# The last two output products of a two-layer decoder step: 512 prompt columns in one matmul, the 32 sample tokens by column tiles

## The chip, the cores and the metric

The kernel runs on one core of a Trainium2 chip. The metric is the device time of one execution in microseconds (us), lower is better; a comparison takes the median of several executions. Five engines work side by side in one core: PE (TensorE, matmuls into PSUM), DVE (VectorE), ACT (ScalarE), POOL (GpSimd, here it issues DMAs) and SP (SyncE, it issues the loads of the weights). They meet only in semaphores.

## The reference

One inference step of two layers, for a prompt of 512 tokens and a sample group of 8 x 4 = 32 tokens that share all weights. The part that matters here is the end of the odd layer (retention):

```python
o = rms_norm(o, ret_g).astype(x.dtype).reshape(b, length, W_C) * jax.nn.silu(g)
return x + gate * (o @ w_out), s_new.astype(state_dtype)
```

`w_out` is 4096 x 2048. The 4096 rows of the contraction are done in two halves of 2048, so there are two products of 2048 x 2048 with 544 tokens each: product 1 (called stage w = 1 below) and product 2 (w = 2), whose result is added to that of product 1. A third product of this kind, w = 0, ends the even layer and is not changed.

## The kernel before

Everything is float32 in memory. A large product is done by splitting each operand into a high part that the float32r format holds exactly and the rest: weights into `W_hi` and `W_lo`, activations into `act_hi` and `act_lo`. Three float32r matmuls per tile, hi*hi, hi*lo and lo*hi, add up to the float32 result.

Tokens lie along the columns, 512 of the prompt and 32 of the samples, 544 in all. They don't fit one PSUM bank of 512 columns, so a product row (128 output features) is computed in two halves of 272 tokens, one PSUM bank each (`product`, `product_half`, L1546): 2 halves x 16 tiles k of the contraction x 3 = 96 matmuls of 128x272. A stage has 16 such rows; the rows of a stage are numbered 0 to 15 here.

For each row, SP loads a block of 128 columns of the weights into one of two slots `W_raw` (1 MB, L269) once the low part of the block two before is made. ACT makes `W_hi` (L607) when PE has left the row before the last, DVE makes `W_lo` (L1018). PE waits for semaphore `lo`. When a half is done PE counts `half`, DVE gates the half and adds the residual (L1392 for 272 columns, L1394 for 240, L1395 and L1398 for the 32 sample tokens) and counts `ev`, which frees the bank. In stage 1 POOL stores the row to DRAM and loads the next residual. In stage 2 PE transposes the finished row (L1528, five transposes in the middle of the first half of the next row), ACT copies it out (L892, L893) and POOL stores it.

A stage begins with the split of the activations: ACT `act_hi` (L935) and DVE `act_lo` (L1365), 16 tiles of 128x544; the first row's matmuls wait for each tile. In stage 1 three more things lie beside rows 0 and 1: the squares and the norm of the last retention head (`squares` on ACT L944 and L949, `head_squares` on DVE L1426 and L1429, `head_norm` on PE L1556 between rows 0 and 1, `head_rstd` on ACT, `gates` on DVE). After row 5 of stage 1 POOL stores the last four mixed tiles and reloads 4.4 MB of them for stage 2 (`reload`, L463).

The order of the work is written out by hand; each engine runs its own list. The lines that the steps of the prediction touch in PE's list are these:

```python
for a, (w, x) in enumerate(((WH, AH), (WH, AL), (WL, AH))):
    last = mm(PJ[:, c, 0:HALF], w[:, par, k], x[:, k, c * HALF:(c + 1) * HALF],
              start=(k == 0 and a == 0), stop=(k == KT - 1 and a == 2))
```

Of the kernel before, what the change touches and what calls it, by code (L numbers as in the profile page):

```python
# [7 lines left out]
ALU = mybir.AluOpType  # L8
ACT = mybir.ActivationFunctionType
AX = mybir.AxisListType.X  # L10
F32 = mybir.dt.float32
# [83 lines left out]
def build(nc, I, O, C):  # L95
    ctx = ExitStack()
    with ctx:
# [40 lines left out]
        def dram(name, shape):  # L138
# [60 lines left out]
        qi = u(6608, 2, NS)  # L199
        CST = u(6672, 2, 512)  # L200
        r3 = u(7696, T)
        SB = u(0, 4, 2, 512, base=U2)
        qk_flat = R3[:, 0:4, :].rearrange("p a b -> p (a b)")

# [20 lines left out]
                 "c_km c_up c_upv c_ms c_rb c_gate c_mst c_ssq c_pst m_hi pool_passed act_passed ad_rows ad_sel b_free c_mfree c_pfree ost_free ")  # L225
        s = {}
        for n in names.split():
            s[n] = sem(n)
# [33 lines left out]

        @block.sync
        def _(sp):
            def load(n, par, src, cols=128):
# [61 lines left out]
            def out_product(base, w):  # L327
                with sp.Fori(0, KT // 2) as m:
                    for j in range(2):
                        load(m * 2 + (base + j), (base + j) % 2, w[:, :, ds(m * 256 + 128 * j, 128)])  # L330
# [7 lines left out]
            out_product(N_WA, woo[:, 0:KT, :])  # L338
            out_product(N_WB, woo[:, KT:2 * KT, :])


        @block.gpsimd
# [248 lines left out]
        def _(act):  # L591
# [295 lines left out]
            def out_product(w, base):  # L887
                def rows_out(r, j):

                    act.wait_ge(s["wtp"], r + 3)  # L890
                    act.wait_ge(s["ost_free"], r + 1)
                    A(ost[:, j, 0:4].rearrange("p a b -> p (a b)"), X[:, j, :], ACT.Copy).then_inc(s["wotp"], 1)  # L892
                    A(ost[0:NS, j, 4], X[0:NS, 2 + j, 0:128], ACT.Copy).then_inc(s["wotp"], 1)  # L893

                def tiles(m, first=False, last=False):
                    for j in range(2):
                        if not (last and j == 1) and not (w == 0 and first and j == 0):
                            split_hi(m * 2 + (base + j + 1), (base + j + 1) % 2)
# [12 lines left out]

                tiles(0, first=True)
                with act.Fori(1, KT // 2 - 1) as m:
                    tiles(m)
                tiles(KT // 2 - 1, last=(w == 2))
                if w == 2:
                    rows_out(KT - 1, 1)

            def split_mixed(w):
                for k in range(KT):  # L920
                    if w > 0:
                        act.wait_ge(raw[k // 4], 16 * w)
# [12 lines left out]
                    A(AH[:, k], rel8[:, k - 8] if w == 1 and k >= 8 else R3[:, k], ACT.Copy).then_inc(s["m_hi"], 1)  # L935

            split_mixed(0)
            out_product(0, N_W0)
# [70 lines left out]
        def _(dve):  # L1009
# [338 lines left out]
            def split_mixed(w):  # L1348
                for k in range(KT):
                    if w == 0 and k == 0:  # L1350
                        link(V.memset(wsum, 0.0))
                    if w == 0 and k == 5:
                        gla_squares(HB - 1)
                        gla_masks(HB - 1, 1)
                    if w == 0 and k == 8:
                        gla_masks(HB - 1, 2)
                    if w == 0 and k == 10:
                        gla_masks(HB - 1, 3)
                    if w == 0 and k == 11:
# [5 lines left out]
                    TT(AL[:, k], rel8[:, k - 8] if w == 1 and k >= 8 else R3[:, k], AH[:, k].bitcast(F32), ALU.subtract).then_inc(s["nl"], 1)  # L1365

            def out_product(w, base, l):

# [3 lines left out]
                def tiles(m, first=False, last=False):  # L1372
                    for j in range(2):
# [17 lines left out]
                        dve.wait_ge(s["half"], n * 2 + 1)  # L1391
                        STT(y[:, 0:HALF], PJ[:, 0, 0:HALF], eps[:, 6:7], resb[:, j, 0:HALF], ALU.mult, ALU.add).then_inc(s["ev"], 1)  # L1392
                        dve.wait_ge(s["half"], n * 2 + 2)
                        link(STT(y[:, HALF:SEQ], PJ[:, 1, 0:SEQ - HALF], eps[:, 6:7], resb[:, j, HALF:SEQ], ALU.mult, ALU.add))  # L1394
                        TT(smp.rearrange("p (b t) -> p b t", t=NQ), PJ[:, 1, SEQ - HALF:HALF].rearrange("p (b t) -> p b t", t=NQ),  # L1395
                           gs.unsqueeze(2).to_broadcast([128, NB, NQ]), ALU.mult).then_inc(s["ev"], 1)
                        dve.wait_ge(s["ev"], n * 2 + 2)
                        TT(y[:, SEQ:T], smp, resb[:, j, SEQ:T], ALU.add).then_inc(s["wy"], 1)  # L1398
# [6 lines left out]
                        if w == 0 and first and j == 0:  # L1405
                            for g in range(4):
                                gla_state_updates(HB - 1, g)

                tiles(0, first=True)
                with dve.Fori(1, KT // 2 - 1) as m:  # L1410
# [113 lines left out]
        def _(pe):  # L1524
# [372 lines left out]
            def product_by_tiles(n, par, ready, beside):  # L1897
# [3 lines left out]
                for k in range(KT):  # L1901
# [7 lines left out]
                    if k in beside:  # L1909
                        beside[k]()  # L1910

            def out_product(w, base, ready):
                p0, p1 = base % 2, (base + 1) % 2
                def beside(r, j):

                    return [lambda: transposed(r, j)] + [lambda: None] * 3 if w == 2 else ()

                if w == 0:
                    product_by_tiles(base, p0, ready, {1: lambda: gla_sample_outputs(HB - 1),
                                                       4: lambda: gla_state_products(HB - 1, 0),  # L1920
                                                       6: lambda: gla_row_sums(HB - 1),
                                                       7: lambda: gla_state_products(HB - 1, 1),
                                                       9: lambda: gla_state_products(HB - 1, 2),
                                                       12: lambda: gla_state_products(HB - 1, 3)})
                else:
                    product(base, p0, ready=ready)
                if w == 1:
                    head_norm(HC - 1)
                product(base + 1, p1, between=beside(0, 0))
                for m in range(1, KT // 2):  # L1930
                    product(m * 2 + base, p0, between=beside(m * 2 - 1, 1))
                    product(m * 2 + (base + 1), p1, between=beside(m * 2, 0))
                if w == 2:
                    transposed(KT - 1, 1)

            out_product(0, N_W0, KT)
            pe.wait_ge(s["wssq"], KT)
# [97 lines left out]
            out_product(1, N_WA, 3 * KT)  # L2035
            pe.sem_inc(s["wtp"], 2)
            out_product(2, N_WB, 4 * KT)


# [22 lines left out]
```

## Time and profile before

| | us |
|---|---|
| median of 3 runs | 3037.97 (3037.62 to 3044.56) |
| the profiled execution | 3048.14, its span 3046.3 |
| PE busy | 2922.5 (96% of the span) |
| chain that ended last, PE's share | 92%, of it 73% L1546 |
| stage 1, PE's rows | from 2627.95 to 2826.4 |
| stage 2, PE's rows | from 2828.15 to 3033.2 |

The profiled execution is 10.2 us above the median of the runs. The profile page gives busy times per engine and groups of instructions by line; the trace gives every instruction with its start, and between which times PE's granted clock stood at 1.00 (2.4 GHz) or 0.50 (1.2 GHz). Where a row stands for several records in line ("x2"), the distance from its start to the start of the next row, divided by the count, is the pace.

### The profile page before, as it was taken

Reading aid. Unit: us, or ns where it says so; the run is one execution under the profiler, and the core shown is the slowest. Engines: PE = TensorE matmul, PEld = TensorE weight load, DVE = VectorE, ACT = ScalarE, POOL = GpSimd, SP = SyncE. Lnnn points to the kernel's source line nnn. Section 1 sums busy time; section 2 is a strip of 40 time slices with the busy share of each in tenths; the row PEclk is TensorE's granted clock in tenths of the full one; section 3 lists DMA queues with packets and bytes.
Section 4 is the critical chain, followed back from the end, with each engine's and each line's share of the span. In section 5 each row is a group of like instructions: output and inputs, shape, how many; then the busy total and the mean of one; then the engine's idle time right before and its main releaser. Section 6 shows DMA issues by size and latency. Waiting matters only on the chain.

```text
span 3046.3 us, 53096 instructions
## 1 busy us (share of the span) xinstructions
PE 2922.5 (96%) x22444; PEld 2708.8 (89%) x22444; DVE 1092.7 (36%) x1560; ACT 879.8 (29%) x1261; POOL 238.5 (8%) x381
## 2 busy tenths in 40 slices
PE   5799999999998998999999999999999999899998
PEld 3589998999998997999898998989899898899998
DVE  4334442233234334334342343424333333423322
ACT  3154543333323223222222221322222222311221
POOL 1020000000000000010100101001010100110111
PEclk8799998999999997999999999999999999999999
DMA  9964434666673443253442525344353443564442
GB/s 322 316 204 118 121 102 119 188 180 196 182 209 102 138 128 95 73 180 99 137 133 89 177 77 179 97 131 147 85 172 98 139 137 97 186 210 135 124 128 65
DMA packets 525812, 442.85 MB, mean 145 GB/s; under 512 B 12255, under 2 KB 492021, under 8 KB 525056
## 3 DMA queue, kind: packets, MB, share of 16 engines
q1 hardware_dynamic: 485664, 300.30, 34.3%
q0 software_dynamic: 39808, 139.43, 13.0%
q8 instruction: 177, 2.90, 0.4%
q14 instruction: 19, 0.16, 0.0%
q10 hardware_dynamic: 144, 0.07, 0.0%
HBM read 370.36 MB, written 72.51 MB: 145 GB/s over the span
## 4 chain that ended last, share of the span: by engine, by line
PE 92%; DMA 5%; DVE 1%; ACT 1%; issue 0%; POOL 0%; SPq 0%; ACTq 0%; DVEq 0%; POOLq 0%
PE PJ L1546 73%; DMA W_raw<-in_ada_w_even 3%; PE X L2012 2%; PE X L1528 2%; PE AD L1563 2%; PE X L2006 2%; PE X L1979 1%; PE X L1963 1%; PE X L1954 1%; PE X L1556 1%; PE X L1563 1%; PE X L1701 1%; DMA W_raw<-in_w_in_even 1%; PE X L1787 1%; PE X L1686 1%; DMA work<-in_x_prompt 0%
## 5 line engine op out<-in xcount | busy, mean ns | idle before, releaser
L1546 PE MATMUL PJ<-act_hi,W_hi 128*128 128x272 f32 x5888 | 1730.3, 294 | 28.2 <-DVE act_lo L1113 15.4
L1546 PE MATMUL PJ<-act_lo,W_hi 128*128 128x272 f32 x5888 | 1705.6, 290 | 0.0
L1546 PE MATMUL PJ<-act_hi,W_lo 128*128 128x272 f32 x5888 | 1703.9, 289 | 0.0
L1546 PEld LDWEIGHTS PJ<-act_hi,W_hi 128*128 128x128 f32 x5888 | 1118.5, 190 | 78.1 <-issue 59.0
L1546 PEld LDWEIGHTS PJ<-act_lo,W_hi 128*128 128x128 f32 x5888 | 1119.1, 190 | 2.9
L1546 PEld LDWEIGHTS PJ<-act_hi,W_lo 128*128 128x128 f32 x5888 | 1116.7, 190 | 0.0
L1018 DVE TENSOR_TENSOR W_lo<-W_raw,W_hi 128x2048 fp32r<-128x2048 f32 x185 | 423.8, 2291 | 632.9 <-ACT W_hi L607 626.5
L607 ACT ACTIVATE W_hi<-W_raw 128x2048 fp32r<-128x2048 f32 x185 | 353.0, 1908 | 272.5 <-PE PJ L1546 255.0
L611 ACT ACTIVATE tiles<-PJ 128x272 f32<-128x272 f32 (+1 forms) x224 | 88.9, 397 | 1062.0 <-PE PJ L1546 1061.8
L1446 DVE SCALAR_TENSOR_TENSOR W_raw<-W_raw,work,X 128x512 f32<-128x512 f32 x128 | 90.0, 745 | 143.6 <-PE X L1963 143.6
L1563 PE MATMUL AD<-W_raw,cs 128*32 128x256 f32 x1280 | 83.9, 406 | 17.6 <-DMA W_raw<-in_ada_w_even 13.2
L1563 PEld LDWEIGHTS AD<-W_raw,cs 128*32 128x32 f32 x1280 | 39.9, 115 | 49.1 <-issue 23.6
L611 ACT ACTIVATE work<-PJ 128x272 f32<-128x272 f32 x50 | 19.8, 397 | 197.9 <-PE PJ L1546 194.5
L1394 DVE SCALAR_TENSOR_TENSOR work<-PJ,eps,work 128x240 f32<-128x240 f32 x32 | 15.0, 468 | 164.9 <-PE PJ L1546 164.9
L528 POOL DMA_DIRECT2D out<-W_raw x64 | 46.5, 727 | 349.1 <-DVE W_raw L1446 344.9
L2012 PEld LDWEIGHTS X<-tiles,work 128*128 128x128 f32 x256 | 46.1, 190 | 30.0 <-issue 19.2
L2012 PE MATMUL X<-tiles,work 128*128 128x512 f32 (+3 forms) x256 | 71.7, 433 | 0.0
L543 POOL DMA_DIRECT2D out<-work x16 | 8.7, 543 | 673.9 <-DVE work L1505 673.9
L469 POOL DMA_DIRECT2D work<-resid x46 | 25.0, 544 | 404.7 <-DVE work L1398 244.8
L2006 PE MATMUL X<-work 128*128 128x512 f32 x128 | 56.2, 592 | 0.0
L1483 DVE TENSOR_TENSOR tiles<-X,work 128x512 f32<-128x512 f32 (+3 forms) x32 | 15.7, 491 | 104.6 <-PE AD L1528 103.8
L909 ACT ACTIVATE work<-tiles 128x544 f32 (+1 forms) x16 | 10.5, 659 | 135.6 <-DVE tiles L1398 135.6
(345 smaller groups left out, 2161.8 us busy)
## 6 DMA issues: line engine op xcount, KB each, us to landing
W_raw<-in_w_in_odd SPq DMA_DIRECT2D x96, 1024.0 KB, 5.8
W_raw<-in_ada_w_even SPq DMA_DIRECT2D x24, 2048.0 KB, 9.4
W_raw<-in_ada_w_odd SPq DMA_DIRECT2D x24, 2048.0 KB, 8.5
W_raw<-in_w_in_even SPq DMA_DIRECT2D x40, 1024.0 KB, 11.1
W_raw<-in_state_ret POOLq DMA_DIRECT2D x64, 512.0 KB, 6.6
out<-W_raw POOLq DMA_DIRECT2D x64, 512.0 KB, 3.2
W_raw<-in_w_out_odd SPq DMA_DIRECT2D x32, 1024.0 KB, 6.1
W_raw<-in_w_out_even SPq DMA_DIRECT2D x16, 1024.0 KB, 6.0
```

The lines of the kernel that those rows point to most:

```text
L528: pool.dma_start(O[9][0][b, ds(h, 1)].rearrange("h (k p) e -> p (h k) e", p=128), SB[:, b % 4]).then_inc(sst[b % 4], 16)
L607: A(WH[:, par], first_raw if isinstance(n, int) and n < 2 else slot[par], ACT.Copy).then_inc(s["hi"], 1)
L611: return A(dst, PJ[:, c, 0:HALF], func).then_inc(s["ev"], 1)
L1018: TT(WL[:, par], raw_w, WH[:, par].bitcast(F32), ALU.subtract).then_inc(s["lo"], 1)
L1446: STT(SB[:, b % 4, kk], SB[:, b % 4, kk], RT[:, T + NS + NB + 4:T + NS + NB + 5], X[:, kk, :], ALU.mult, ALU.add).then_inc(s["c_upv"], 1)
L1528: return nc.tensor.transpose(out, in_, ident[0:rows, 0:rows])
L1546: last = mm(PJ[:, c, 0:HALF], w[:, par, k], x[:, k, c * HALF:(c + 1) * HALF], start=(k == 0 and a == 0), stop=(k == KT - 1 and a == 2))
L1556: last = mm(X[:, banks[c], 0:HALF], lhs, src[:, c * HALF:(c + 1) * HALF], start=True, stop=True)
L1563: last = mm(bank[g:g + 32, 0:256], cs[:, 9 * k:9 * k + 32], w[:, k], start=(k < 4), stop=(k >= KT - 4), tile_position=(0, g))
L1686: last = mm(out, vtok[:, b, 64 * kv:64 * kv + 64], PT[:, b, 1], start=(b == 0), stop=True)
L2006: last = mm(X[:, kk, :], KTK[:, t, 128 * kk:128 * kk + 128], CT[:, t], start=(t == 0), stop=(t == 3))
L2012: last = mm(X[:, 2 + e % 2, 128 * t:SEQ], CT[:, t, 128 * e:128 * e + 128], RAT[:, RAOFF[t]:RAOFF[t] + SEQ - 128 * t], start=(t == 0), stop ...
```

## The change

In stages 1 and 2 the prompt and the sample tokens are parted. The 512 prompt columns of a row are one matmul of 128x512 per tile and part, 16 x 3 = 48, into one whole bank (row r uses bank r mod 2). The 32 sample tokens are no longer a part of it: their activations are copied as plain float32 to `asmp`, and each tile of 32 columns becomes the stationary operand while 128 columns of the raw float32 weights move (`sample_rows`, L1948). Four such matmuls have four column positions of the array, their outputs stand in 32 rows each of one bank; 16 make a row. ACT copies the four partial sums out (L908), and one more matmul with a selection matrix adds them and turns them to features by tokens (`sample_columns`, L1954). `sample_rows` of row r stands ahead of tile 4 of that row (tile 15 for row 0, tile 8 for row 1), `sample_columns` ahead of tile 9 (for row 0: ahead of tile 2 of row 1; for row 1: tile 12). As the raw weights are now read by PE, the load of a block has to wait until `sample_rows` of the block two before has passed.

```diff
             def load(n, par, src, cols=128, rows=False):
...
+                if rows:
+                    sp.wait_ge(s["half"], n * 2 - 3)
                 sp.dma_start(slot[par][:, :, 0:cols], src).then_inc(wld[par], 16)
...
                         if not (last and j == 1) and not (w == 0 and first and j == 0):
                             split_hi(m * 2 + (base + j + 1), (base + j + 1) % 2)
+                        if w > 0:
+                            act.wait_ge(s["half"], m * 4 + (2 * base + 2 * j + 1))
+                            A(sums, PS, ACT.Copy).then_inc(s["t_copy"], 1)
...
+                    TT(AL[:, k, cols], rel8[:, k - 8, cols] if w == 1 and k >= 8 else R3[:, k, cols],
+                       AH[:, k, cols].bitcast(F32), ALU.subtract).then_inc(s["nl"], 1)
+                    if w > 0 and k % 4 == 3:
...
+                        V.tensor_copy(asmp[:, k - 3:k + 1], rows).then_inc(s["nls"], 1)
...
+                            dve.wait_ge(s["t_done"], m * 2 + (KT * (w - 1) + j + 1))
...
+                            dve.wait_ge(s["half"], n * 2 + 2)
+                            STT(y[:, 0:SEQ], PJ[:, (base + j) % 2, 0:SEQ], eps[:, 6:7], resb[:, j, 0:SEQ], ALU.mult, ALU.add)\
+                                .then_inc(s["ev"], 1)
...
+            def sample_rows(n, par):
+
+                pe.wait_ge(s["ev"], n * 2)
+                for k in range(KT):
+                    g = 32 * (k % 4)
+                    last = mm(PS[g:g + 32], asmp[:, k], slot[par][:, k], start=(k < 4), stop=(k >= KT - 4), tile_position=(0, g))
+                last.then_inc(s["half"], 1)
+
+            def sample_columns(at):
+
+                pe.wait_ge(s["t_copy"], at)
+                mm(PT32, sums, sel[:, :], start=True, stop=True).then_inc(s["t_done"], 1)
+
+            def prompt_product(n, par, w, ready=None, beside={}):
...
+                    for a, (wt, x) in enumerate(((WH, AH), (WH, AL), (WL, AH))):
+                        last = mm(PJ[:, par, 0:SEQ], wt[:, par, k], x[:, k, 0:SEQ],
+                                  start=(k == 0 and a == 0), stop=(k == KT - 1 and a == 2))
+                last.then_inc(s["half"], 1)
+
+            def wide_out_product(w, base, ready):
...
+                prompt_product(base, par[0], w, ready, {KT - 1: first_rows})
+                if w == 1:
+                    head_norm(HC - 1)
+                prompt_product(base + 1, par[1], w, None, {2: lambda: sample_columns(at + 1), 8: second_rows,
+                                                           12: lambda: sample_columns(at + 2)})
+                for r in range(2, KT):
...
+                    prompt_product(base + r, par[r % 2], w, None, {4: rows, 9: lambda: sample_columns(at + r + 1)})
```

How this moves PE's list, in a row of stage 2 of the changed kernel, from tile 3 to tile 4. `W_raw` is the slot of raw weights, the operand `work` holds `asmp`, and `ident` marks the transposes of the finished row:

```order
L1966 MATMUL PJ<-act_hi,W_hi 128x512
L1966 MATMUL PJ<-act_lo,W_hi 128x512
L1966 MATMUL PJ<-act_hi,W_lo 128x512
L1948 MATMUL X<-W_raw,work 32x128 [waits ev]
L1948 MATMUL X<-W_raw,work 32x128 x15
L1559 MATMUL X<-ident,work 128x128 [waits wotp,wy]
L1559 MATMUL X<-ident,work 128x128 x3
L1559 MATMUL X<-ident,work 32x128
L1966 MATMUL PJ<-act_hi,W_hi 128x512
```

Before, only the transposes parted the 96 narrow matmuls of a row; now 16 matmuls in another tiling of the array stand ahead of them, and in stage 1, where nothing parted them, these 16 stand alone.

ACT's list at the start of stage 1, before. `W_hi` is the block of row 1, L944 and L949 are the squares of the last head:

```order
L935 ACTIVATE act_hi<-work 128x544 [waits half,mixed_loaded3] x4
L607 ACTIVATE W_hi<-W_raw 128x2048 [waits half,w_loaded0]
L944 ACTIVATE tiles<-AD 128x4x32 [waits c_os]
L949 ACTIVATE work<-tiles 128x544 [waits c_oe]
L949 ACTIVATE work<-tiles 128x544
L949 ACTIVATE work<-tiles 128x544 [waits c_ssq] x2
L607 ACTIVATE W_hi<-W_raw 128x2048 [waits half,w_loaded1]
```

and of the change:

```order
L946 ACTIVATE act_hi<-work 128x512 [waits half,mixed_loaded3] x4
L614 ACTIVATE W_hi<-W_raw 128x2048 [waits half,w_loaded0]
L908 ACTIVATE work<-X 128x128 [waits half]
L955 ACTIVATE tiles<-AD 128x4x32 [waits c_os]
L960 ACTIVATE work<-tiles 128x544 [waits c_oe]
L960 ACTIVATE work<-tiles 128x544
L960 ACTIVATE work<-tiles 128x544 [waits c_ssq] x2
L614 ACTIVATE W_hi<-W_raw 128x2048 [waits half,w_loaded1]
L908 ACTIVATE work<-X 128x128 [waits half]
```

The copy of the partial sums (L908), which waits for `sample_rows` of row 0, now stands ahead of the squares.

SP's list of the change in the loop over the rows of stage 1. `lo` counts low parts made by DVE, `half` is counted by PE:

```order
L273 ISA [waits lo]
L274 ISA [waits half]
L274 DMA W_raw<-in_w_out_odd 128x16x128
L273 ISA [waits lo]
L274 ISA [waits half]
L274 DMA W_raw<-in_w_out_odd 128x16x128
```

The waits for `half` are new; before, a load stood behind `lo` alone.

## Rows read from the trace of the kernel before

**Rows 1.** The page: the chain that ended last, by engine, the costliest group, and one of ACT.

```profile
PE 92%; DMA 5%; DVE 1%; ACT 1%; issue 0%; POOL 0%; SPq 0%; ACTq 0%; DVEq 0%; POOLq 0%
...
L1546 PE MATMUL PJ<-act_hi,W_hi 128*128 128x272 f32 x5888 | 1730.3, 294 | 28.2 <-DVE act_lo L1113 15.4
...
L607 ACT ACTIVATE W_hi<-W_raw 128x2048 fp32r<-128x2048 f32 x185 | 353.0, 1908 | 272.5 <-PE PJ L1546 255.0
```

**Rows 2.** Stretches, L1546 alone: rows 1 to 15 of stage 1, then of stage 2.

```profile
2645.50:2826.30 180.80, 180.79 (x1440) 180.65 (x1440) 1.00 0.56 165
2844.06:3033.20 189.14, 184.62 (x1442) 181.46 (x1440) 1.00 0.39 112
```

**Rows 3.** PE in order of time: two float32r matmuls of 512 columns. Columns: start, us, instruction.

```profile
2574.72 0.64 PE L1963 MATMUL X<-row_stacks 96*128 96x512 f32 x2
2575.19 0.29 PE L1546 MATMUL PJ<-act_hi,W_hi 128*128 128x272 f32 x1
```

**Rows 4.** The page: float32 matmuls of 512 columns, two records each, one after another.

```profile
L2006 PE MATMUL X<-work 128*128 128x512 f32 x128 | 56.2, 592 | 0.0
```

**Rows 5.** PE in order of time: column tiles with 512 columns moving, four side by side.

```profile
1692.85 0.29 PE L1546 MATMUL PJ<-act_hi,W_lo 128*128 128x272 f32 x1
1693.06 1.92 PE L1954 MATMUL X<-W_raw,tiles 128*32 128x512 f32 x16
1694.92 0.39 PE L1546 MATMUL PJ<-act_hi,W_hi 128*128 128x272 f32 x1
```

**Rows 6.** PE in order of time: column tiles with 256 columns moving, 16 matmuls.

```profile
902.26 1.93 PE L1563 MATMUL AD<-W_raw,cs 128*32 128x256 f32 x32
904.13 0.39 PE L1546 MATMUL PJ<-act_hi,W_hi 128*128 128x272 f32 x1
```

**Rows 7.** PE in order of time: four records of a selection matmul in full width.

```profile
737.58 0.61 PE L1571 MATMUL AD<-sel,tiles 128*128 128x9 f32 x4
738.05 0.37 PE L1546 MATMUL PJ<-act_hi,W_hi 128*128 128x272 f32 x1
```

**Rows 8.** PE in order of time, stage 2: the transposes within a row.

```profile
2859.69 0.71 PE L1528 MATMUL X<-ident,work 128*128 128x128 f32 x5
2860.16 0.37 PE L1546 MATMUL PJ<-act_hi,W_hi 128*128 128x272 f32 x1
```

**Rows 9.** Stretches of all engines: PE from stage 1 on, then an idle time and after.

```profile
2627.90:2633.60 5.70, 5.65 (x25) 5.57 (x25) 5.25 (x9) 4.58 (x9) 0.00 (x0) 0.50 1.02 392
516.00:520.20 4.20, 0.00 (x0) 0.00 (x0) 2.22 (x9) 2.76 (x7) 0.00 (x0) 1.00 0.00 0
520.90:524.20 3.30, 3.30 (x31) 1.67 (x20) 3.02 (x2) 1.09 (x2) 0.00 (x0) 0.50 0.02 5
...
2828.20:2838.00 9.80, 9.80 (x48) 6.68 (x49) 9.80 (x16) 8.98 (x15) 1.39 (x3) 1.00 0.25 86
```

**Rows 10.** DVE in order of time, start of stage 1.

```profile
2641.27 0.44 DVE L1426 COPY work<-work 128x544 f32<-128x544 f32 x1
2641.81 2.39 DVE L1429 TENSOR_TENSOR work<-work 128x544 f32<-128x544 f32 x3
```

**Rows 11.** ACT in order of time, start of stage 1.

```profile
2638.93 0.25 ACT L944 ACTIVATE tiles<-AD 128x128 f32<-128x128 f32 x1
```

**Rows 12.** PE in order of time: the sum of the squares, then row 1.

```profile
2644.79 1.08 PE L1556 MATMUL X<-work,ones 128*128 128x272 f32 x4
2645.51 0.49 PE L1546 MATMUL PJ<-act_hi,W_hi 128*128 128x272 f32 x1
```

**Rows 13.** POOL in order of time: the reload of the mixed tiles.

```profile
2719.14 2.99 POOL L463 DMA_DIRECT2D tiles<-mixed_odd  x4 [8.00 <-DMA mixed_odd<-tiles]
```

**Rows 14.** Loads of W_raw issued from 2712 to 2725: issue, and time to landing.

```profile
L269 SPq DMA_DIRECT2D W_raw<-in_w_out_odd x1: 373/373/373, 2722.6 to 2722.6; - x1
...
DMA to landing us min/median/max: 18.9/18.9/18.9
```

**Rows 15.** DVE in order of time, start of stage 2.

```profile
2827.28 10.25 DVE L1365 TENSOR_TENSOR act_lo<-tiles,act_hi 128x544 fp32r<-128x544 f32 x16
```

More of the change, by code:

```diff
@@ L201, in build @@
         r3 = u(7696, T)
+        sums = u(8240, 128)
+        PS, PT32 = X[:, 4, 0:128], X[:, 4, 128:128 + NS]
+        asmp = u(4928, KT, NS)
         SB = u(0, 4, 2, 512, base=U2)
@@ L264, in _, with load @@
         def _(sp):
-            def load(n, par, src, cols=128):
+            def load(n, par, src, cols=128, rows=False):
                 if not isinstance(n, int) or n >= 2:
                     sp.wait_ge(s["lo"], n - 1)
+                if rows:
+                    sp.wait_ge(s["half"], n * 2 - 3)
                 sp.dma_start(slot[par][:, :, 0:cols], src).then_inc(wld[par], 16)
@@ L325, in _, with out_product @@
                     ada_pair(h * 6 + (24 + j), ao, h * 1536 + 256 * j)
-            def out_product(base, w):
-                with sp.Fori(0, KT // 2) as m:
+            def out_product(base, w, start=0, rows=False):
+                for j in range(2 * start):
+                    load(base + j, (base + j) % 2, w[:, :, 128 * j:128 * j + 128])
+                with sp.Fori(start, KT // 2) as m:
                     for j in range(2):
-                        load(m * 2 + (base + j), (base + j) % 2, w[:, :, ds(m * 256 + 128 * j, 128)])
+                        load(m * 2 + (base + j), (base + j) % 2, w[:, :, ds(m * 256 + 128 * j, 128)], rows=rows)
             out_product(N_W0, woe)
@@ L934, in split_mixed @@
                             act.wait_ge(s["b_gate"], 2 * HB - 1 + k - (KT - 2))
-                    A(AH[:, k], rel8[:, k - 8] if w == 1 and k >= 8 else R3[:, k], ACT.Copy).then_inc(s["m_hi"], 1)
+                    cols = slice(0, T if w == 0 else SEQ)
+                    A(AH[:, k, cols], rel8[:, k - 8, cols] if w == 1 and k >= 8 else R3[:, k, cols], ACT.Copy).then_inc(s["m_hi"], 1)
             split_mixed(0)
@@ L1364, in split_mixed @@
                     dve.wait_ge(s["m_hi"], KT * w + k + 1)
-                    TT(AL[:, k], rel8[:, k - 8] if w == 1 and k >= 8 else R3[:, k], AH[:, k].bitcast(F32), ALU.subtract).then_inc(s["nl"], 1)
+                    cols = slice(0, T if w == 0 else SEQ)
+                    TT(AL[:, k, cols], rel8[:, k - 8, cols] if w == 1 and k >= 8 else R3[:, k, cols],
+                       AH[:, k, cols].bitcast(F32), ALU.subtract).then_inc(s["nl"], 1)
+                    if w > 0 and k % 4 == 3:
+                        rows = rel8[:, k - 11:k - 7, SEQ:T] if w == 1 and k >= 8 else R3[:, k - 3:k + 1, SEQ:T]
+                        V.tensor_copy(asmp[:, k - 3:k + 1], rows).then_inc(s["nls"], 1)
             def out_product(w, base, l):
@@ new lines, in prompt_product @@
+            def prompt_product(n, par, w, ready=None, beside={}):
+                pe.wait_ge(s["lo"], n + 1)
+                pe.wait_ge(s["ev"], n * 2 - (0 if ready is not None else 2))
+                for k in range(KT):
+                    if ready is not None:
+                        pe.wait_ge(s["nl"], ready + k + 1)
+                    if k in beside:
+                        beside[k]()
+                    for a, (wt, x) in enumerate(((WH, AH), (WH, AL), (WL, AH))):
+                        last = mm(PJ[:, par, 0:SEQ], wt[:, par, k], x[:, k, 0:SEQ],
+                                  start=(k == 0 and a == 0), stop=(k == KT - 1 and a == 2))
+                last.then_inc(s["half"], 1)
@@ new lines, in wide_out_product, with first_rows, second_rows, rows @@
+            def wide_out_product(w, base, ready):
+                par = (base % 2, (base + 1) % 2)
+                at = KT * (w - 1)
+                def first_rows():
+                    pe.wait_ge(s["nls"], 4 * w + 1)
+                    sample_rows(base, par[0])
+                def second_rows():
+                    if w == 2:
+                        transposed(0, 0)
+                    sample_rows(base + 1, par[1])
+                prompt_product(base, par[0], w, ready, {KT - 1: first_rows})
[4 more added lines that the diff above has]
+                for r in range(2, KT):
+                    def rows():
+                        sample_rows(base + r, par[r % 2])
+                        if w == 2:
+                            transposed(r - 1, (r - 1) % 2)
+                    prompt_product(base + r, par[r % 2], w, None, {4: rows, 9: lambda: sample_columns(at + r + 1)})
+                if w == 2:
+                    transposed(KT - 1, 1)
@@ L1912, in out_product @@
             def out_product(w, base, ready):
                 p0, p1 = base % 2, (base + 1) % 2
[L1914 to L1934, printed above, removed]
+                product_by_tiles(base, p0, ready, {1: lambda: gla_sample_outputs(HB - 1),
+                                                   4: lambda: gla_state_products(HB - 1, 0),
+                                                   6: lambda: gla_row_sums(HB - 1),
+                                                   7: lambda: gla_state_products(HB - 1, 1),
+                                                   9: lambda: gla_state_products(HB - 1, 2),
+                                                   12: lambda: gla_state_products(HB - 1, 3)})
@@ L1936, in _ @@
+                for r in range(1, KT):
+                    product(base + r, (p0, p1)[r % 2])
             out_product(0, N_W0, KT)
```

36 lines of the change are left out of this document (23 added, 13 removed).

## The prediction

> **What bounds the kernel now.** I read the chain that ended last first: PE holds 92% of it, and L1546, the narrow matmuls, is the costliest group [rows 1]. Then the stretches with L1546 alone: in rows 1 to 15 of stage 1 PE issues 1440 matmuls in 180.80 us without a gap, 0.1256 us each, 12.05 us per row; in stage 2 the same 15 rows take 189.14, 12.61 per row, since the transposes part each row [rows 2]. So in both stages every us that a row gains or loses on PE is a us of the kernel, times 15, and DVE, ACT and the loads are late nowhere. Only at the start of each stage is something else late.
>
> **The wide matmuls.** A row loses 96 matmuls of 272 columns and gets 48 of 512. No wide float32r matmul stands in such a stream before; the nearest row is L1963, two of 512 columns in the same format, between narrow ones: 2574.72 to 2575.19 is 0.47 us for two, 0.235 each [rows 3]. It is not what the columns alone would give: the granted clock was 1.00 (2.4 GHz), so 512 columns are 0.2133. The narrow ones show the same ratio, 0.1256 against 272/2.4 = 0.1133, 11% over, and 0.235 is 10% over. So the surplus grows with the columns, and few large matmuls save little of it. I take 0.234: 48 x 0.234 = 11.23 us, 0.82 less than 12.05. The bounds: at the columns alone 10.24; if the surplus of the narrow one (0.0123) were a fixed part of each matmul, 0.2256, 10.83; with 2% more than 0.234, 11.46.
>
> The Trainium skill gives for a warm stream a pace of the columns over 2.4 GHz plus about 2.5 ns (TensorE: Matmul & The Clock Gate, Wait — 56ns, not 53.3ns?), 0.2157 for 512 columns. By that rule a wide row would take 10.35 us. The trace's 0.235 [rows 3] speaks against it for float32r.
>
> **The sample tiles.** Sixteen float32 matmuls with 32 columns stationary and 128 moving. The nearest rows are the same tiling with more columns: 16 matmuls (32 records) with 256 moving take 904.13 - 902.26 = 1.87 us to the next narrow one [rows 6], eight with 512 moving 1.86 [rows 5]. Four side by side cost what one costs: a float32 record of 512 columns takes 56.2/128 = 0.439 alone [rows 4], and the 16 records of [rows 5] make four such times. 128 columns are thus 0.110 a set of four, and the 8 sets with 128 columns fewer give 1.87 - 8 x 0.110 = 0.99. The entry into the tiling costs too: 1693.06 - 1692.85 = 0.21 from the last narrow start, 0.09 more than the stream's pace [rows 5, 2]. Together 1.08. Below, if the sets ran at half of this, 0.6; above, with 0.13 a set if loading the stationary operands can't keep up, 1.3.
>
> **The selection matmul** is in full width: four records take 738.05 - 737.58 = 0.47 [rows 7], two take 0.24.
>
> **A row.** Stage 1: 11.23 + 1.08 + 0.24 = 12.55 against 12.05, 0.50 slower, times 15 = 7.5. Stage 2: the transposes stay, 0.47 from first to next matmul [rows 8] (before, 12.61 - 12.05 = 0.56: the second matmul after them also came late, which a wide one hides): 13.02 against 12.61, 0.41, times 15 = 6.2. Row 1 has two selections, its own and that of row 0, one more per stage: 0.5. Sum 14.2 us slower.
>
> What lies beside PE in a row: the evacuation (one of 512 columns instead of 272 + 240) has a whole row's time, as the banks alternate; ACT's `W_hi` (1.9 us [rows 1]) and its copy fill some 2.2 of 12.5 us. I cost these at nothing. The load is the one with less cover: it starts after the tiles, 12 x 0.234 + 1.08 = 3.9 us into row r - 2, instead of one row earlier.
>
> **The start of stage 1.** The first row waits for `act_hi` and `act_lo`, which come from a DMA; PE starts at about 2627.9 as before. Its clock stands at 0.50 until 2633.6, and 25 narrow matmuls run in these 5.7 us, 0.228 each [rows 9]. Wide ones take 0.427 at that clock, so 13 run; the other 35 at 0.234 take 8.2, the tiles 1.08: the row ends at 2642.9 instead of 2644.79 [rows 12]. But the tiles, ahead of tile 15, end only near 2642.3, and ACT's copy of the sums stands ahead of the squares in its list. Before, the squares were under way by 2638.93 [rows 11] and the last sum on DVE ended at 2641.81 + 2.39 = 2644.20 [rows 10]. Now: copy to 2642.6, `tiles` to 2642.9 (0.25, [rows 11]), first square, some 0.7, to 2643.6, DVE's copy 0.44 and three sums 2.39 [rows 10], 2646.5. PE's sum of the squares, and behind it row 1, wait for this: row 1 starts at 2647.3 instead of 2645.51 [rows 12], 1.8 late, although row 0 was done 1.9 earlier. PE idles 3.4 us. After an idle time of 4.2 us (516.0 to 520.2) the clock stood at 0.50 in 520.9 to 524.2 [rows 9]; the same stretch of 3.4 us at half speed costs 1.7. After the 1.8 us idle ahead of stage 2 it did not fall (1.00 behind it [rows 9]). The new one is nearer to the first: 1.7 more.
>
> **The reload in stage 1.** POOL issues the reload at 2719.14 [rows 13], about 13.2 us after row 6 began (five rows of 12.05 behind 2645.5: 2705.8). The load of weights issued beside it, at 2722.6, took 18.9 us to land [rows 14]; before, nobody waited, since the block was needed two rows later. Now row 9's load leaves 3.9 us into row 7, beside the same reload (0.7 us into row 7), and lands after 18.9: 22.8 - 12.55 = 10.2 us into row 8. ACT waits there with `W_hi` of row 9 at the head of its list (1.9 us [rows 1]), and behind it the copy of row 8's sums, which PE's selection ahead of tile 9 needs at 27 x 0.234 + 1.08 = 7.4. It comes at 12.4: PE idles 5.0 us, and by the clock as above 1.7 more. Sum 6.7.
>
> **The start of stage 2.** Row 0 took 15.9 us (2828.15 to 2844.06): its first half was paced by DVE, 10.25/16 = 0.64 us per tile [rows 15], with 0.38 of matmuls, and the second half followed. Now a tile has 3 x 0.234 = 0.70 of matmuls, PE is never starved, and the row takes 11.23 + 1.08 + 0.1 = 12.4: 3.5 gained. DVE's `W_lo` of row 1 ends near 2840, just ahead of its use. The tail after the last row is the same within 0.1.
>
> **Sum.** 14.2 + 1.8 + 1.7 + 6.7 - 3.5 = 20.9 us slower. The span becomes 3067.2 from 3046.3; the profiled execution of before (3048.14) lies 10.2 above the median of 3037.97, so the median becomes 3059.
>
> **Rivals.**
> A, full pace: in a long stream the wide matmuls run at their columns, 0.2133, and the loads of their operands are hidden. 1536 of them at 0.2133 instead of 0.234 are 31.8 us less: 3027, faster than before by 0.36%. Each ns of pace is worth 1.54 us; at 0.220 the result equals the time before. Against it stand both float32r sizes of the trace; for it, that L1963 comes in pairs beside other work, and a long stream might run cleaner. 0.13. The page of the Trainium skill named above states this rule, with some 2.5 ns more per matmul; by it the time would be 3031.
> B, fixed part: 0.2256 per wide matmul, 12.9 us less: 3046, within 0.3%. 0.12.
> C, the reload is harmless, because the transfer lands some 5 us earlier than the one before did: 3059 - 6.7 = 3052. For it: the time to land is of a single load. 0.17.
> D, the tiles cost more: if four at 128 columns don't run side by side, 32 records of 0.110 are 3.5 us, 2.5 more in 32 rows, 80 us: about 3140. [rows 5, 6] speak against it; a milder form (0.13 a set, or waits in each row) gives 3065 to 3080. 0.08 in all.
> The forecast, both stalls and 0.234: 0.50, its own range 3050 to 3069.
>
> **Chances.** A difference within 0.3% (9 us) is about what a measurement of this kernel can't tell from none. Faster by more: half of A, whose pace may lie a little over its columns, 0.07. Within 0.3% (3029 to 3047): the rest of A, B, and a small part of C, 0.21. Slower: 0.72. The range reaches from between A and B to the milder D: 3038 to 3072.
>
> **What the profile will show.** Right: the pace of L1966 in the stream 0.234, rows of 12.5 in stage 1 and 13.0 in stage 2; L1948 to the next matmul about 1.0; PE idle ahead of L1556's successor some 3.4 us for DVE's sums; ACT waiting for a DMA of `W_raw` once, near row 8, with PE behind it. Wrong: a pace under 0.22, tiles over 1.5 us, or no wait at the selection of row 8.

## The result, and the profile after

| | before | after |
|---|---|---|
| median, 5 runs each | 3037.97 (3037.62 to 3048.99) | 3066.13 (3062.53 to 3071.44) |
| ratio of the runs, 95% interval | | 1.008 (1.0061 to 1.0098) |
| span of the profiled execution | 3046.3 | 3069.6 |
| from PE's first matmul of stage 1 to the end of the span | 418.3 | 443.3 |

The change makes the kernel slower by 0.8%. The last line of the table is the surer measure: ahead of stage 1 both kernels issue the same work, and PE reached stage 1 at 2627.95 before and at 2626.25 after, so the two stages and the tail lost 25.0 us. The two medians are 28.2 us apart.

The page of the changed kernel, the chain that ended last (by engine), the costliest group of the two stages, and the whole of ACT's high parts. They answer to [rows 1]:

```profile
PE 92%; DMA 4%; DVE 2%; ACT 1%; issue 0%; POOL 0%; SPq 0%; ACTq 0%; DVEq 0%; POOLq 0%
...
L614 ACT ACTIVATE W_hi<-W_raw 128x2048 fp32r<-128x2048 f32 x185 | 352.9, 1908 | 247.9 <-PE PJ L1966 185.9
...
L1966 PE MATMUL PJ<-act_hi,W_hi 128*128 128x512 f32 x512 | 210.6, 411 | 12.4 <-DVE act_lo L1377 12.4
```

PE still holds 92% of the chain: the loss is in what PE does, and in a few places where it waits. PE in order of time, around the sample tiles and the selection of row 5 of stage 1 (columns: start, us, instruction). They answer to [rows 3], [rows 5, 6] and [rows 7]:

```profile
2687.67 0.39 PE L1966 MATMUL PJ<-act_lo,W_hi 128*128 128x512 f32 x1
2687.90 0.40 PE L1966 MATMUL PJ<-act_hi,W_lo 128*128 128x512 f32 x1
2688.22 1.08 PE L1948 MATMUL X<-W_raw,work 128*32 128x128 f32 x32
2689.24 0.50 PE L1966 MATMUL PJ<-act_hi,W_hi 128*128 128x512 f32 x1
2689.57 0.40 PE L1966 MATMUL PJ<-act_lo,W_hi 128*128 128x512 f32 x1
...
2692.58 0.39 PE L1966 MATMUL PJ<-act_hi,W_lo 128*128 128x512 f32 x1
2692.81 0.30 PE L1954 MATMUL X<-sel,work 128*128 128x32 f32 x2
2692.95 0.47 PE L1966 MATMUL PJ<-act_hi,W_hi 128*128 128x512 f32 x1
2693.26 0.39 PE L1966 MATMUL PJ<-act_lo,W_hi 128*128 128x512 f32 x1
```

Read the distances of the starts. A wide matmul follows the last one after 0.23; over rows 2 to 6 of stage 1 the mean is 0.2316. The tiles begin 0.32 after the last wide start, 0.09 more than the stream, and last 1.02 until the next wide one. The selection costs 0.14. The first wide matmul behind either holds PE longer than the stream's 0.23: 0.33 behind the tiles, 0.31 behind the selection. Then the same for the transposes of stage 2 behind the tiles, 0.52 to the next wide matmul, which answers to [rows 8]:

```profile
2890.71 0.77 PE L1559 MATMUL X<-ident,work 128*128 128x128 f32 x5
2891.23 0.47 PE L1966 MATMUL PJ<-act_hi,W_hi 128*128 128x512 f32 x1
```

From the trace of each kernel, what a row takes on PE (start of its first matmul to that of the next row; rows without a stall are all alike within 0.04):

| | before | after | difference |
|---|---|---|---|
| stage 1, row 0 | 17.57 | 19.44 | +1.9 |
| stage 1, row 1 | 12.27 | 14.52 | +2.3 |
| stage 1, 12 rows without a stall | 12.03 | 12.55 | +0.52 each |
| stage 1, row 8 | 12.03 | 21.14 | +9.1 |
| stage 1, row 15, with the wait for stage 2 | 13.93 | 14.55 | +0.6 |
| stage 2, row 0 | 15.92 | 13.96 | -2.0 |
| stage 2, row 1 | 12.61 | 13.31 | +0.7 |
| stage 2, rows 2 to 14 | 12.60 | 13.05 | +0.45 each |

Where PE waited: PE in order of time at the end of row 0 of stage 1 and in row 8, with the idle time before an instruction and what ended it; [rows 12] show the first place before.

```profile
2641.03 0.40 PE L1966 MATMUL PJ<-act_hi,W_lo 128*128 128x512 f32 x1
2644.85 1.43 PE L1587 MATMUL X<-work,ones 128*128 128x272 f32 x4 [3.43 <-DVE work L1460]
2645.69 1.01 PE L1966 MATMUL PJ<-act_hi,W_hi 128*128 128x512 f32 x1
...
2742.77 0.40 PE L1966 MATMUL PJ<-act_hi,W_lo 128*128 128x512 f32 x1
2748.66 0.64 PE L1954 MATMUL X<-sel,work 128*128 128x32 f32 x2 [5.49 <-ACT work L908]
```

Both were forecast, with 3.4 us and 5.0 us. What held them is to be read on ACT, at the start of stage 1 and in row 8:

```profile
2635.39 1.91 ACT L614 ACTIVATE W_hi<-W_raw 128x2048 fp32r<-128x2048 f32 x1
2640.60 0.28 ACT L908 ACTIVATE work<-X 128x128 f32<-128x128 f32 x1 [3.31 <-PE X L1948]
2640.78 0.27 ACT L955 ACTIVATE tiles<-AD 128x128 f32<-128x128 f32 x1
2641.08 1.82 ACT L960 ACTIVATE work<-tiles 128x544 f32<-128x544 f32 x3
...
2746.53 1.91 ACT L614 ACTIVATE W_hi<-W_raw 128x2048 fp32r<-128x2048 f32 x1 [19.24 <-DMA W_raw<-in_w_out_odd]
2748.35 0.26 ACT L908 ACTIVATE work<-X 128x128 f32<-128x128 f32 x1
```

In the first place ACT sits 3.31 us ahead of the copy (L908), and the squares (L960) come behind it; in the second it sits 19.24 us ahead of the high part, until the load lands, and the copy that PE's selection needs comes 1.8 us after. The load took 19.3 us to land, against 18.9 before [rows 14].

And the clock, in stretches of the changed kernel. The column with 1.00 or 0.50 is PE's granted clock; the lines with next to no PE time are the idle times, each followed by the stretch behind it. They answer to [rows 9]:

```profile
2644.30:2645.60 1.30, 0.75 (x3) 0.68 (x4) 0.47 (x2) 0.00 (x0) 0.00 (x0) 1.00 1.14 284
2645.70:2649.00 3.30, 3.30 (x11) 2.60 (x9) 0.00 (x0) 1.91 (x1) 0.00 (x0) 0.50 0.03 8
2743.10:2747.90 4.80, 0.07 (x1) 0.00 (x0) 0.00 (x0) 1.37 (x1) 0.00 (x0) 1.00 1.08 283
2748.10:2754.70 6.60, 6.04 (x15) 4.88 (x16) 2.74 (x4) 0.51 (x2) 0.00 (x0) 0.50 0.01 4
2844.60:2846.40 1.80, 0.06 (x1) 0.00 (x0) 1.49 (x3) 1.65 (x4) 0.23 (x1) 1.00 0.00 0
2847.10:2850.30 3.20, 3.20 (x9) 2.55 (x8) 3.20 (x7) 3.20 (x7) 1.07 (x2) 0.50 0.22 87
```

The clock was at 0.50 three times: behind the first wait, behind the second, and at the start of stage 2, behind an idle time of 1.8 us that had not done it before. The stretches shown lie just inside; from edge to edge the trace has 3.4, 6.8 and 3.4 us at 0.50.

### The profile page after: what moved, and what is told of

It reads as the page before. It is cut to its first block, busy times and chain, and to the rows that moved or that the text cites. A ratio compares the mean times of both kernels' runs of the same rounds, so it can differ in the third digit from the quotient of the medians.

```text
span 3069.6 us, 52305 instructions
## 1 busy us (share of the span) xinstructions
PE 2933.8 (96%) x21996; PEld 2640.1 (86%) x21996; DVE 1085.6 (35%) x1536; ACT 888.0 (29%) x1293; POOL 238.9 (8%) x381
## 4 chain that ended last, share of the span: by engine, by line
PE 92%; DMA 4%; DVE 2%; ACT 1%; issue 0%; POOL 0%; SPq 0%; ACTq 0%; DVEq 0%; POOLq 0%
PE PJ L1577 60%; PE PJ L1966 12%; DMA W_raw<-in_ada_w_even 2%; PE X L2084 2%; PE X L1559 2%; PE AD L1594 2%; PE X L2078 2%; PE X L2051 1%; PE X L1948 1%; PE X L2035 1%; PE X L2026 1%; PE X L1587 1%; PE X L1732 1%; PE X L1594 1%; DMA W_raw<-in_w_out_odd 1%; PE X L1818 1%
## 5 line engine op out<-in xcount | busy, mean ns | idle before, releaser
L1577 PE MATMUL PJ<-act_hi,W_hi 128*128 128x272 f32 x4864 | 1428.4, 294 | 15.8 <-DVE act_lo L1124 15.4
L1577 PE MATMUL PJ<-act_lo,W_hi 128*128 128x272 f32 x4864 | 1407.6, 289 | 0.0
L1577 PE MATMUL PJ<-act_hi,W_lo 128*128 128x272 f32 x4864 | 1406.4, 289 | 0.0
L1577 PEld LDWEIGHTS PJ<-act_hi,W_hi 128*128 128x128 f32 x4864 | 922.8, 190 | 60.2 <-issue 46.2
L1577 PEld LDWEIGHTS PJ<-act_lo,W_hi 128*128 128x128 f32 x4864 | 923.3, 190 | 2.9
L1577 PEld LDWEIGHTS PJ<-act_hi,W_lo 128*128 128x128 f32 x4864 | 921.2, 189 | 0.0
L1966 PE MATMUL PJ<-act_hi,W_hi 128*128 128x512 f32 x512 | 210.6, 411 | 12.4 <-DVE act_lo L1377 12.4
L1966 PE MATMUL PJ<-act_hi,W_lo 128*128 128x512 f32 x512 | 204.7, 400 | 0.0
L1966 PE MATMUL PJ<-act_lo,W_hi 128*128 128x512 f32 x512 | 204.5, 399 | 0.0
L1966 PEld LDWEIGHTS PJ<-act_hi,W_hi 128*128 128x128 f32 x512 | 98.4, 192 | 37.1 <-issue 16.5
L1966 PEld LDWEIGHTS PJ<-act_hi,W_lo 128*128 128x128 f32 x512 | 97.8, 191 | 22.6
L1966 PEld LDWEIGHTS PJ<-act_lo,W_hi 128*128 128x128 f32 x512 | 98.5, 192 | 20.4
```

Of the source, the lines that this page charges most:

```text
L1966: last = mm(PJ[:, par, 0:SEQ], wt[:, par, k], x[:, k, 0:SEQ], start=(k == 0 and a == 0), stop=(k == KT - 1 and a == 2))
```

## The experiments

All timed runs are compared with the kernel before, run on the same chip beside them. Its median there was 3044.6 (13 runs, 3037.5 to 3051.1) for the squares ahead, the reload in pieces, the quarter of the tiles and the 384 columns, and 3047.3 (17 runs, 3038.9 to 3054.7) for the other three, so medians are read against that, not against 3037.97, and an edited version is set beside the changed kernel by its ratio (1.008 for the changed kernel). A few us in one place show in the trace and not in the medians: in the traces here PE reached stage 1 between 2624.2 and 2632.7 us, all with the same work ahead of it. I therefore give the time from PE's first matmul of stage 1 to the end of the span as well: 418.3 before, 443.3 changed.

**Squares ahead of the copy.**

```diff
+                        if w == 1 and first and j == 0:
+                            squares(HC - 1)
                         if w > 0:
                             act.wait_ge(s["half"], m * 4 + (2 * base + 2 * j + 1))
                             A(sums, PS, ACT.Copy).then_inc(s["t_copy"], 1)
```

> The changed kernel with one edit: at the start of stage 1 ACT does the squares of the last head before it copies the partial sums of row 0. My theory: in the changed kernel the squares stand behind that copy, which waits for the tiles of row 0, so the sum of the squares on PE comes 3.4 us after row 0 is done, and PE's clock falls to 0.50 for 3.4 us behind the idle time (about 1.8 more). Then this kernel needs, from PE's first wide matmul of stage 1 to the first of row 1, about 17.6 us or less instead of 19.44, row 1 takes 12.7 instead of 14.52 (no fall of the clock), and the whole is about 4 us shorter: near 3062. Rival: DVE itself is late with the sums, because it makes the low part of row 1's weights first (it ends at 2639.6 in the changed kernel's trace); then the start changes by less than 0.5 us.

One execution, 3063.36; from stage 1 on 436.0. Row 0 took 17.26 and row 1 12.96. ACT and DVE at the start of stage 1, and PE at the end of row 0:

```profile
2636.46 0.25 ACT L953 ACTIVATE tiles<-AD 128x128 f32<-128x128 f32 x1
2636.74 1.21 ACT L958 ACTIVATE work<-tiles 128x544 f32<-128x544 f32 x2
2639.27 0.66 ACT L958 ACTIVATE work<-tiles 128x544 f32<-128x544 f32 x1 [1.31 <-DVE work L1455]
```

```profile
2636.59 2.29 DVE L1027 TENSOR_TENSOR W_lo<-W_raw,W_hi 128x2048 fp32r<-128x2048 f32 x1 [0.73 <-ACT W_hi L614]
2638.80 0.44 DVE L1455 COPY work<-work 128x544 f32<-128x544 f32 x1
```

```profile
2641.87 1.15 PE L1585 MATMUL X<-work,ones 128*128 128x272 f32 x4 [1.23 <-DVE work L1458]
2642.66 0.60 PE L1964 MATMUL PJ<-act_hi,W_hi 128*128 128x512 f32 x1
```

Against the start of the stage the squares begin 3.5 us earlier, right behind `W_hi`, and PE's wait shrinks from 3.43 to 1.23. The rival has the rest: the 1.31 on ACT is DVE, which makes the low part of row 1's weights (L1027) ahead of its copy for the sums (L1455). The clock did not fall here. Rows 0 and 1 together gained 3.7 us, as the theory said; in row 8 PE idled 4.75 us instead of 5.49 and the clock was at 0.50 for 3.4 us instead of 6.8, and at the start of stage 2 it did not fall at all, which gave another 2.0 and 1.5 in places that the edit does not touch.

**The reload in four pieces.**

```diff
                     store_mixed(HC - 1)
                     for q in range(4):
                         reload(1, q)
-                with pool.Fori(start, KT // 2 - 1) as m:
-                    steps(m)
+                        steps(start + q)
```

> The changed kernel with one edit: the reload of the mixed tiles in stage 1 is issued in four pieces, one ahead of each pair of rows from row 6 on, instead of all 4.4 MB at once. My theory: the 8.6 us that row 8 lost (21.14 against 12.55) come from one load of weights that took 19.3 us beside the reload, with ACT's high part and, behind it, the copy of row 8's sums waiting for it, and from the clock at 0.50 behind the idle time. Spread, a load has some 1.1 MB beside it and lands in 7 to 11 us, under the 13 to 14 that can be hidden: row 8 takes 12.55, no row over 12.7, and the median is about 8.6 us below the changed kernel's, near 3058. Rival: the load is late because it now waits for the tiles of two rows before, whatever the reload does; then some rows of stage 1 still take over 14 us and the gain is under 3 us.

Median 3065.11 (4 runs), ratio 1.007 (1.0046 to 1.0093); from stage 1 on 433.3. The medians can't tell it from the changed kernel; the trace can: row 8 took 12.55, and no row from 2 to 14 over 12.58. ACT in rows 8 and 9, with the loads that it waited for:

```profile
2733.73 1.92 ACT L617 ACTIVATE W_hi<-W_raw 128x2048 fp32r<-128x2048 f32 x1 [8.55 <-DMA W_raw<-in_w_out_odd]
2737.45 0.28 ACT L911 ACTIVATE work<-X 128x128 f32<-128x128 f32 x1 [1.80 <-PE X L1951]
2747.75 1.91 ACT L617 ACTIVATE W_hi<-W_raw 128x2048 fp32r<-128x2048 f32 x1 [10.03 <-DMA W_raw<-in_w_out_odd]
2750.00 0.28 ACT L911 ACTIVATE work<-X 128x128 f32<-128x128 f32 x1 [0.33 <-PE X L1951]
```

ACT still waits for loads, with a piece of the reload beside each; the first of them, which answers to the one of 19.3 us, landed after 8.6. But the copy (L911) is now released by PE's tiles, not by the high part. The load's later start alone does no harm, so the rival falls: it takes the later start and the reload together. The stage is 10.0 us shorter, 8.6 of it in row 8; the rest is the start of stage 2, where the clock did not fall this time (row 0 took 12.41).

**The copy ahead of the high part.**

```diff
+                        if w > 0 and not first:
+                            act.wait_ge(s["half"], m * 4 + (2 * base + 2 * j + 1))
+                            A(sums, PS, ACT.Copy).then_inc(s["t_copy"], 1)
                         if not (last and j == 1) and not (w == 0 and first and j == 0):
                             split_hi(m * 2 + (base + j + 1), (base + j + 1) % 2)
-                        if w > 0:
+                        if w > 0 and first:
```

> The changed kernel with one edit: from row 2 of each stage on, ACT copies a row's partial sums before it makes the high part of the next row's weights. It parts the two waits of the stall in row 8 of stage 1. My theory: the selection then finds its sums in time (ACT no longer holds them behind the late load), and the late load is felt only where its weights are used: it lands 11.0 us into row 8, high and low part take 4.3 more, so row 9 begins 2.7 us late instead of 5.9, at 15.3 instead of 12.55 after row 8, and the clock falls for less or not at all: row 8 takes 15 to 17 us instead of 21.1. All other rows stay at 12.55 and 13.05. Rival: the order on ACT does not matter and the load alone sets the stall; then row 8 takes 21 us again. A further rival: the high part, which now starts only after the tiles, is late in every row; then rows rise above 12.55.

One execution, 3069.55; from stage 1 on 439.6. Row 8 took 15.62, row 9 14.21 and all others from row 2 on 12.55 and 13.05. ACT in row 8, and PE at the start of row 9:

```profile
2741.47 0.28 ACT L906 ACTIVATE work<-X 128x128 f32<-128x128 f32 x1 [10.47 <-PE X L1951]
2748.76 1.92 ACT L614 ACTIVATE W_hi<-W_raw 128x2048 fp32r<-128x2048 f32 x1 [7.01 <-DMA W_raw<-in_w_out_odd]
```

```profile
2749.76 0.40 PE L1969 MATMUL PJ<-act_hi,W_lo 128*128 128x512 f32 x1
2753.06 0.50 PE L1969 MATMUL PJ<-act_hi,W_hi 128*128 128x512 f32 x1 [2.90 <-DVE W_lo L1032]
```

The same late load, but now PE waits for what the load feeds, the low part of the weights, 2.90 us instead of 5.49. So about half of the idle time in row 8 was the order of ACT's list, the other half the load itself. The clock fell behind this wait too (0.50 for 3.4 us), which is row 9's extra 1.7.

**A quarter of the sample tiles.**

```diff
-                for k in range(KT):
+                for k in range(4):
                     g = 32 * (k % 4)
-                    last = mm(PS[g:g + 32], asmp[:, k], slot[par][:, k], start=(k < 4), stop=(k >= KT - 4), tile_position=(0, g))
+                    last = mm(PS[g:g + 32], asmp[:, k], slot[par][:, k], start=True, stop=True, tile_position=(0, g))
```

> The changed kernel with 4 instead of 16 matmuls for the sample tokens of each row: 12 of the 16 contraction tiles are left out of the sample outputs of stages 1 and 2. My theory: one set of four side by side costs 0.109 us a record pair half, so 8 sets become 2 and each row loses 6 x 0.109 = 0.65 us, over 32 rows 21 us; from the first record to the next wide matmul 0.36 instead of 1.01, rows of stage 1 take 11.9 (under the 12.05 of the kernel before), the median is near 3045. Rival: the price of the tiles is mostly the change of tiling and the waits around it; then the rows stay above 12.3 us and the gain is under 8 us.

Median 3049.94 (10 runs), ratio 1.0015 (1.0002 to 1.0028): by the ratios about 20 us faster than the changed kernel. Rows took 11.89 in stage 1 and 12.39 in stage 2. PE around the tiles:

```profile
2684.29 0.40 PE L1966 MATMUL PJ<-act_hi,W_lo 128*128 128x512 f32 x1
2684.62 0.43 PE L1948 MATMUL X<-W_raw,work 128*32 128x128 f32 x8
2684.97 0.50 PE L1966 MATMUL PJ<-act_hi,W_hi 128*128 128x512 f32 x1
```

0.35 instead of 1.02 with the same 0.33 ahead: the six sets less are 0.67, 0.11 each, as the prediction had from [rows 4]. The rival falls; what does not go with the number of sets is the small part, about 0.3 of 1.2 us (0.09 ahead, 0.35 and 0.10 behind, less two sets of 0.11). Without three quarters of the sample work a row of stage 1 is 0.14 below the row of before, so in a row this work is what stands between the change and a gain. Row 8 still had its stall, and a longer one: 22.5 us, with PE idle for 7.6, since the shorter rows hide less of a load that took 20.8 us here.

**384 columns.**

```diff
-                        last = mm(PJ[:, par, 0:SEQ], wt[:, par, k], x[:, k, 0:SEQ],
+                        last = mm(PJ[:, par, 0:384], wt[:, par, k], x[:, k, 0:384],
```

> The changed kernel with 384 instead of 512 prompt columns in the wide matmuls and in their evacuation: 128 prompt tokens are left out of stages 1 and 2. It measures how the pace of a float32r matmul hangs on its columns. Theory: the surplus over the columns at 2.4 GHz grows with the columns (0.0123 us at 272, 0.0207 at 512): 384 then take 0.1755 to 0.177 us. Rival 1: it is fixed beyond some size, 0.160 + 0.0207 = 0.181. Rival 2: it comes from the loads of the stationary operands that run beside (one per matmul, of the same size always): then it would not have grown from 272 to 512, and 384 would take about 0.172 (0.160 + 0.012). Rows of stage 1 near 9.7 us.

One execution, 2990.23. PE in the stream:

```profile
2683.97 0.34 PE L1966 MATMUL PJ<-act_hi,W_hi 128*128 128x384 f32 x1
...
2685.02 0.34 PE L1966 MATMUL PJ<-act_hi,W_hi 128*128 128x384 f32 x1
```

Six matmuls in 1.05 us, 0.175 each, where the columns at 2.4 GHz are 0.160: 9% over. With 0.1256 for 272 (11% over) and 0.232 for 512 (9% over) the surplus grows with the columns, 0.012, 0.015 and 0.018; both rivals are out (0.181 and 0.172). It does not grow in proportion: the three lie on one line, 0.0055 us for each matmul and 6% over the columns (an estimate from the first and the last, which gives 0.1751 for 384). The stall of row 8 was not there, but rows 2 and 9 took 13.3 us with rows of 9.85 as the rule. There PE's tiles waited 1.85 and 2.38 us for DVE's evacuation of the row before; DVE came late to it, in row 2 behind the gates and in row 9 behind 8.0 us of waiting for a residual.

**Both stalls mended.** The edits of the first two experiments together.

> The changed kernel with both edits: squares ahead of the copy at the start of stage 1, and the reload in four pieces. My theory: all stalls that the change made are gone, 4 + 8.6 us: near 3053 to 3054, and what is left against the kernel before is the rows: 30 x 0.45 = 14 us more, less some 2 at the start of stage 2. It stays slower than before by 0.4 to 0.6%. Rival: the stalls were the whole loss; then it is at or under 3038.

Median 3063.52 (4 runs), ratio 1.0049 (1.003 to 1.0067), 15 us slower than the kernel before; from stage 1 on 429.6, 11.3 above it. Rows 12.55 and 13.05, row 0 of the stages 17.13 and 12.42, and behind the first 6 us of stage 1 the clock was not at 0.50 again before the tail. The stalls were not the whole loss; the rows remain.

**Row 0 by tiles in the kernel before.**

```diff
                 else:
-                    product(base, p0, ready=ready)
+                    product_by_tiles(base, p0, ready, {})
```

> The kernel before with the one part of the change that the account says pays: in row 0 of stages 1 and 2 the 96 narrow matmuls go tile by tile, both halves of a tile before the next tile, as in the product of the even layer; all tokens stay in the narrow matmuls. Theory: row 0 of stage 2 is no longer paced twice, 12.1 us plus 0.6 for the evacuation of both banks at once instead of 15.9, 3.2 gained; at stage 1 the squares on DVE hold the gain to 0.6. Together 3 to 4 us below the kernel before, 0.1%: near 3034.5, at the edge of what can be told; the trace shows row 0 of stage 2 at 12.1 to 12.8. Rival: DVE, which makes the low part of row 1's weights after the activations, is what sets the start of row 1; then nothing is gained.

Median 3043.37 (12 runs), ratio 0.9986 (0.9974 to 0.9998); from stage 1 on 414.8, 3.5 below the kernel before. Row 0 took 17.19 and 12.75 instead of 17.57 and 15.92. DVE and PE at the end of row 0 of stage 2:

```profile
2837.47 2.28 DVE L1018 TENSOR_TENSOR W_lo<-W_raw,W_hi 128x2048 fp32r<-128x2048 f32 x1
...
2840.27 0.50 DVE L1392 SCALAR_TENSOR_TENSOR work<-PJ,eps,work 128x272 f32<-128x272 f32 x1 [0.45 <-PE PJ L1905]
```

```profile
2840.22 0.29 PE L1905 MATMUL PJ<-act_hi,W_lo 128*128 128x272 f32 x1
2840.92 0.36 PE L1546 MATMUL PJ<-act_hi,W_hi 128*128 128x272 f32 x1 [0.41 <-DVE work L1392]
```

`W_lo` is done before PE is; what PE waits for is the evacuation of the bank, 0.41 us. This is the one version here that beats both kernels, by little: its interval ends 0.02% short of no change.

## Why the prediction was right, step by step

**The wide matmul** was the term on which the sign hung. From two matmuls of L1963 [rows 3] it was put at 0.234; the stream runs at 0.2316, so 48 of them are 11.12 us and not 11.23. Rival A, the columns alone, is out, and so is rival B, a fixed surplus (0.2256), though a part of the surplus, some 0.0055 us, is fixed. The figure of the Trainium skill (TensorE: Matmul & The Clock Gate, Wait — 56ns, not 53.3ns?), 0.2157, does not hold for float32r here.

**The sample tiles:** 1.08 forecast, 0.09 + 1.02 + 0.10 = 1.21 measured. The last 0.10, the longer first wide matmul behind them, was left out of the forecast. The quarter of the tiles shows that the sets make up most of it, 0.11 each. Rival D is out.

**The selection:** 0.24 forecast, 0.14 + 0.08 = 0.22 measured, the 0.08 again in the first wide matmul behind it. [Rows 7] were four records of 9 columns, 0.117 each; here the two records start only 0.03 apart. The load of the first one's stationary operand began 0.22 us ahead of it here, beside the wide matmul, and together with it in [rows 7].

**The row** was forecast as 11.23 + 1.08 + 0.24 = 12.55, and by the trace it is 11.12 + 1.21 + 0.22 = 12.55. That it came out exact is luck: a pace put 1% too high paid for the two slow wide matmuls that were left out.

**Rows of stage 2:** +0.41 forecast, +0.45 measured, as the transposes take 0.52 and not 0.47. That a wide matmul hides the lateness behind them is not so: the first one behind the transposes also takes 0.32, but it took as much behind the tiles, so it is not counted twice. All rows of both stages together some +15, forecast 14.2.

**The start of stage 1:** +1.8 forecast for row 0, +1.9 measured, and the clock fell, as forecast, for 1.7 more. The experiment with the squares shows both the cause and that only 2.2 of the 3.4 us are ACT's. The rest is, by the waits in its trace, the order of DVE's list, which the forecast had not counted; no run changed that order.

**The reload:** the place (row 8, selection), the cause and the chain were right; the size was 6.7 forecast, 8.6 measured. The idle time was 5.5 for 5.0, since the load left 0.2 us later in its row than forecast and landed after 19.3 us instead of 18.9; the larger part is the clock, which stayed at 0.50 for 6.8 us and not 3.4. The spread reload shows that it takes the reload, the reordered copy that it takes ACT's order for half of it. Rival C is out.

**The start of stage 2:** -3.5 forecast, -2.0 measured. The step that failed is the clock: from the trace of before the forecast took it that the 1.8 us idle ahead of stage 2 leave it at 1.00, and it fell in this execution (0.50 in 2847.1 to 2850.3) and in the one with the copy ahead, and not in the other seven. With the squares ahead, the spread reload or both, row 0 took 12.41, as the sum had it (12.4). That the same idle time does it in some executions only is shown; what decides it is open.

The sum, 20.9 forecast, was 25.0 in the traces and 18.5 to 29.8 by the interval of the runs. Where the 25.0 went, within 0.3: the rows 15, the start of stage 1 1.9 and the clock there 1.7, row 8 8.6, the start of stage 2 -2.0. Of the 4.1 that the forecast lacked, the clock in row 8 and at the start of stage 2 is 2.9.

## What to carry to other kernels

Price the largest term by the nearest row of the same number format, not by the columns and the clock: 1536 matmuls turn the 0.018 us that each takes over its columns into 28 us, more than the whole loss of 25. When a raw operand gets a second reader, ask in which engine's list the new copy stands and what is behind it, and how late its buffer now starts to be filled; the cover was enough in 31 rows of 32. And an idle time of PE costs its own length plus what the clock takes behind it, which came to between nothing and 3 us here.

## What the runs showed of the hardware

- A float32r matmul in a stream at granted clock 1.00 took 0.1256, 0.175 and 0.232 us for 272, 384 and 512 columns, 9 to 11% over the columns at 2.4 GHz, with loads of stationary operands of the same size beside each. It hardly depends on the DMA beside it: rows took 12.55 us in a stretch with 220 GB/s (from 2713.0 on) and in one with 131 (from 2762.0 on). Where the surplus comes from was not tried.
- Four column tiles side by side cost what one matmul costs, down to 128 moving columns: 0.11 us a set of float32 records, a quarter of the 0.439 that a record of 512 columns takes alone [rows 4]. It takes 0.09 us more to get into the tiling, and the first wide matmul behind it takes 0.10 more.
- An idle time of 1.8 us at the same place dropped the clock to 0.50 for 3.4 us in two of the nine executions whose traces stand behind this text, and not in the others. Its length alone does not decide it: in the execution with 384 columns the clock fell behind 1.85 us in row 2 and stayed at 1.00 behind 2.38 us in row 9.
- The part of the program ahead of stage 1, the same in all kernels, ended 8.5 us apart in nine executions (2624.2 to 2632.7); a difference of a few us between two medians of this kernel is within that.
